# First RMS norms: squares added over the channel tiles on VectorE instead of TensorE, and the four first conditioning units issued back to back

**Profiler page.** One profiled execution on the slowest core, in us unless ns is written; L12 is line 12 of the kernel. 1 busy time (PEld: TensorE's weight loads), 2 busy tenths in 40 slices (PEclk: granted clock), 3 DMA queues, 4 the chain that ended last, 5 costly groups with the idle time before them and its releaser, 6 DMA issues.

```text
span 2031.8 us, 35667 instructions
## 1 busy us (share of the span) xinstructions
PE 1948.3 (96%) x13771; PEld 1881.1 (93%) x13771; DVE 1182.5 (58%) x1881; ACT 802.7 (40%) x1338; POOL 344.1 (17%) x319
## 2 busy tenths in 40 slices
PE   7699999999999999999999989799999999999997
PEld 5699999999999998988899878799999999999997
DVE  5865555555555354566756666755555555655554
ACT  3732322323343244455446554432232322444442
POOL 0322222222100001013113141222222222000000
PEclk9799999999999999999999989899999999999998
DMA  7122222222498785453333423122222221663742
GB/s 279 41 77 84 74 72 76 74 84 74 133 353 288 238 272 182 136 144 84 108 100 104 120 63 94 53 75 72 75 74 84 72 73 56 232 208 124 230 160 94
DMA packets 279190, 255.82 MB, mean 126 GB/s; under 512 B 12770, under 2 KB 224217, under 8 KB 279081
## 3 DMA queue, kind: packets, MB, share of 16 engines
q1 hardware_dynamic: 278925, 254.35, 39.5%
q10 hardware_dynamic: 164, 0.09, 0.0%
HBM read 224.08 MB, written 30.42 MB: 125 GB/s over the span
## 4 chain that ended last, share of the span: by engine, by line
PE 85%; DVE 7%; ACT 4%; issue 2%; POOL 1%; DMA 1%; SPq 0%; DVEq 0%; ACTq 0%; POOLq 0%
PE banks L634 45%; PE banks L670 26%; PE banks L579 9%; PE banks L585 2%; DVE mwl L1434 1%; PE banks L606 1%; ACT mwh L1162 1%; DVE y L395 1%; PE banks L590 1%; DMA xinB<-in_x_prompt 1%; DVE xT L1536 1%; DVE xo L1439 1%; ACT xo L992 0%; PE banks L828 0%; PE banks L823 0%
## 5 line engine op out<-in xcount | busy, mean ns | idle before, releaser
L634 PE MATMUL banks<-xo,woh 128*128 128x272 f32 x4928 | 943.9, 291 | 36.8 <-DVE xo L1439 19.9
L634 PEld LDWEIGHTS banks<-xo,woh 128*128 128x128 f32 x4928 | 783.3, 190 | 39.2 <-issue 20.9
L634 PE MATMUL banks<-xo,wol 128*128 128x272 f32 x2464 | 717.8, 291 | 0.0
L670 PE MATMUL banks<-ahl,woh 128*128 128x384 f32 (+1 forms) x2112 | 516.1, 327 | 0.6 <-DVE wol L1596 0.4
L634 PEld LDWEIGHTS banks<-xo,wol 128*128 128x128 f32 x2464 | 468.7, 190 | 0.0
L670 PEld LDWEIGHTS banks<-ahl,woh 128*128 128x128 f32 x2112 | 370.1, 188 | 13.3 <-issue 12.2
L670 PE MATMUL banks<-ahl,wol 128*128 128x384 f32 (+1 forms) x1056 | 344.0, 326 | 0.0
L1455 DVE TENSOR_TENSOR pp<-pp,banks 128x544 f32<-128x544 f32 x220 | 154.6, 720 | 213.5 <-PE banks L634 213.4
L1596 DVE TENSOR_TENSOR wol<-ws,woh 128x512 fp32r<-128x512 f32 x264 | 182.9, 696 | 140.0 <-ACT woh L1109 139.0
L1109 ACT ACTIVATE woh<-ws 128x512 fp32r<-128x512 f32 x264 | 164.1, 624 | 167.5 <-PE banks L670 167.0
L579 PE MATMUL banks<-hh,mwh 128*128 128x384 f32 (+1 forms) x600 | 206.7, 345 | 11.5 <-DVE mwl L1434 8.0
(11 more groups left out here) (206 smaller groups left out, 1824.0 us busy)
## 6 DMA issues: line engine op xcount, KB each, us to landing
ws<-in_w_ffn_down SPq DMA_DIRECT2D x264, 256.0 KB, 3.4
ws<-in_w_ffn_up SPq DMA_DIRECT2D x88, 512.0 KB, 4.5
aiD<-in_w_ada SPq DMA_DIRECT2D x112, 256.0 KB, 4.6
ws<-in_w_in SPq DMA_DIRECT2D x51, 512.0 KB, 3.8
hidden<-post SPq DMA_DIRECT2D x88, 272.0 KB, 2.6
araw<-hidden SPq DMA_DIRECT2D x88, 192.0 KB, 4.6
ws<-in_w_out SPq DMA_DIRECT2D x24, 512.0 KB, 3.6
ai<-in_w_ada SPq DMA_DIRECT2D x4, 2048.0 KB, 20.0
```

Source lines behind the costliest of these rows:

```text
L634: mm = pe.matmul(out, w[:, s, P * k:P * (k + 1)], x_operand(h, j, x)[:, k, :], start=(k == 0 and a == 0), stop=(k == 3 and a == 2))
L670: mm = pe.matmul(ps[4 * (p % 2) + m][:, 0:n], l[:, down_slot(s), P * m:P * (m + 1)], ahl[:, k, x, 0:n], start=(k == 0 and a == 0), stop=(k ...
```

**Starting point.**

| what | before |
|---|---|
| median of 3 runs | 2033.23 us (2030.52 to 2034.76) |
| profiled execution, its own time | 2033.73 us |
| its span in the trace | 2031.8 us |
| TensorE busy (share of span) | 1948.3 us (96%) |
| VectorE busy | 1182.5 us (58%) |
| ScalarE busy | 802.7 us (40%) |
| GpSimd busy | 344.1 us (17%) |
| granted TensorE clock, mean | 0.981 |

**Task.**

```python
ada = silu(c) @ w_ada + b_ada            # 9 x 1024 conditioning values for each of 9 vectors c
sh1, sc1, g1, ... = split(ada, 9)
h = rms_norm(x, ln1) * (1 + sc1) + sh1   # mean of x*x over the 1024 channels
x = x + 0.5 * g1 * swiglu(h, w_f1_up, w_f1_down)
...                                      # token mixing, then a second FFN, then a last norm
```

**Patch.** The squares of a half are added over the 8 tiles by three VectorE operations (8 tiles to 4, to 2, to 1), in place in `y`; TensorE then takes one sum over the 128 partitions a half. The two additions stand first in VectorE's order. TensorE's conditioning products of units 0 and 1 stand one behind the other ahead of the second half's sum, and each later select stands a unit later. VectorE's scaling of the tiles is distributed differently: five tiles of half 0 ahead of the gain (before: eight, and two of half 1), and five tiles of half 1 behind the first split.

```diff
+            def half_sum(prep):
+                pe.wait_ge(f_add, prep + 1)
+                for t in range(2):
+                    mm = pe.matmul(norm_bank(prep)[:, t, :], ones[:, :], y_tile(prep, 0)[:, t], start=True, stop=True)
+                mm.then_inc(n_ss, 1)
...
-            square_sums(0, 0, KT)
+            half_sum(0)
             pe.wait_ge(s_cs, 2)
             for u in range(AU_FIRST):
-                if u == 1:
-                    square_sums(1, 0, 4)
-                if u:
-                    pe.wait_ge(s_aevc, u)
-                    if u >= 2:
-                        pe.wait_ge(s_ada, u - 1)
+                if u >= 2:
+                    pe.wait_ge(s_aevc, u - 1)
+                    if u > 2:
+                        pe.wait_ge(s_ada, u - 2)
                     ada_select(ps[0], aev0)
-                if u == 1:
-                    square_sums(1, 4, KT)
                 pe.wait_ge(s_ai[u], 16)
                 for k in range(KT):
                     ada_rows(ps[6 + u % 2], k, first_ada(u)[:, k, :]).then_inc(s_apc, 1)
-            pe.wait_ge(s_aevc, AU_FIRST)
-            pe.wait_ge(s_ada, AU_FIRST - 1)
-            ada_select(ps[0], aev0)
+                if u == 1:
+                    half_sum(1)
+            for u in (AU_FIRST - 2, AU_FIRST - 1):
+                pe.wait_ge(s_aevc, u + 1)
+                pe.wait_ge(s_ada, u)
+                ada_select(ps[0], aev0)
...
+            def add_squares(prep):
+                y = y_of(prep)
+                dve.wait_ge(f_sq, KT * (prep + 1))
+                step(dve.tensor_tensor(y[:, 0:2], y[:, 0:2], y[:, 2:4], ALU.add))
+                step(dve.tensor_tensor(y[:, 0:2, 0:2], y[:, 0:2, 0:2], y[:, 0:2, 2:4], ALU.add))
+                dve.tensor_tensor(y[:, 0:2, 0], y[:, 0:2, 0], y[:, 0:2, 1], ALU.add).then_inc(f_add, 1)
+            add_squares(0)
+            add_squares(1)
             ada_sums_of(0)
             norm_factor(0)
-            half_scale(0, 0, 2)
             ada_store_of(0)
-            half_scale(0, 2, 4)
             ada_sums_of(1)
-            half_scale(0, 4, 6)
+            half_scale(0, 0, 3)
             ada_store_of(1)
             ada_sums_of(2)
-            half_scale(0, 6, KT)
+            norm_factor(1)
             ada_store_of(2)
-            norm_factor(1)
             ada_sums_of(3)
-            half_scale(1, 0, 2)
+            half_scale(0, 3, 5)
             ada_store_of(3)
             dve.wait_ge(s_ada, 4)
             norm_coef(0, 1, R_LN1)
-            half_scale(1, 2, KT)
+            half_scale(0, 5, KT)
+            half_scale(1, 0, 3)
             x_low(0, 0)
             w_low((0, 0), 0, 0)
+            half_scale(1, 3, KT)
             x_low(0, 1)
```

More of the change, by code:

```diff
@@ L287, in program @@
         d_m = sem("down_step_done"); s_xacc = sem("residual")
-        f_sq = sem("half_square"); s_cf = sem("norm_gain_ready"); y_k = [sem(f"half{h}_scaled") for h in range(2)]; y_sh = [sem(f"half{h}_shifted") for h in range(2)]; s_ys = sem("samples_shifted")
+        f_sq = sem("half_square"); f_add = sem("half_squares_added"); s_cf = sem("norm_gain_ready"); y_k = [sem(f"half{h}_scaled") for h in range(2)]; y_sh = [sem(f"half{h}_shifted") for h in range(2)]; s_ys = sem("samples_shifted")
         s_T = sem("half_combined"); x_hi = [sem(f"half{h}_high") for h in range(2)]; x_lo = [sem(f"half{h}_split") for h in range(2)]
```

**Estimate beforehand.** The prediction took VectorE to carry the early chain to the gain, with TensorE bounding what follows: 7.6 us earlier less 1.0 us given back is net 6.6 us, 2033.2 - 6.6 = 2026.6 us, between 2023.0 and 2031.5 us.

**Outcome.** New time over old: 0.9978, so close to no change.

| what | before | after |
|---|---|---|
| median of 20 runs | 2033.35 us (2030.52 to 2036.60) | 2028.57 us (2027.37 to 2030.23) |
| profiled execution, its own time | 2033.73 us | 2028.54 us |
| its span in the trace | 2031.8 us | 2026.6 us |
| TensorE busy | 1948.3 us | 1938.0 us |
| VectorE busy | 1182.5 us | 1191.5 us |

The ratio after to before is 0.9978, with a 95% interval of 0.9972 to 0.9984: the medians differ by 4.8 us, and the interval stands for 3.3 to 5.7 us. TensorE's busy time falls by 10.3 us and VectorE's rises by 9.0 us, the additions (2 x 4.44 us) above all; neither number is the gain.

The account below looks back on a forecast made before the run.

Parts of the forecast that it names:

- this mechanism: Start of the kernel: sums of squares leave TensorE, 9.10 us a half ahead of the conditioning products; gain 7.6 us earlier.
- VectorE as the carrier of the chain: From half 1's squares at 25.54 us, VectorE's additions, factors, scalings, copies and stores run to 42.5 us and set the gain.
- 1.5 us allowed for selects: Added to VectorE's 42.5 us for TensorE's selects, putting the gain near 44 us.
- the weights fitted: Conditioning weights: transfers ebb near 39 us and the last unit needs some 4 us after, taken to agree with the gain's place.
- The additions' price: VectorE's added sums of squares: 3808 elements a half, some 4.6 us.
- The give-back: Five scalings, 3.4 us, placed where VectorE had idled 2.39 us ahead of the split at 60.68 us, cost 1.0 us.
- The clock as the strongest way to the other side: TensorE's clock stays at 0.50 through conditioning products and selects; time about 2034.5 us; no chance of its own given.
- the 52 us of that rival: Where the gain would come if half-rate conditioning products and selects became the chain; no chance of its own given.
- Nothing later should eat it: After the first 90 us the net 6.6 us saved survives to the end, because TensorE bounds what follows.

**Why the prediction was right in direction and too large in size.**

The forecast was 2026.6 us, 6.6 us less than before; measured were 2028.57 us and 4.8 us (3.3 to 5.7 us by the interval). The time lies in the range, the forecast saving above the interval. Traced from step to step, the saving was 7.1 us at the norm's gain (`coef`, made when all four units are stored; 7.6 us forecast), 6.0 us at a later pair of splits into high and low parts, 5.8 us at the start of the long stream of up products, 5.4 us at the first down product and 5.2 us at the end of the profiled executions; the medians differ by 4.8 us.

**What made the kernel faster.** In the kernel before, TensorE summed the squares in front of and between the conditioning products. Its chain of waits shows it (start, us, what):

```profile
19.46 9.10 PE banks L606 x32
28.56 1.85 PE banks L585 x16
30.41 3.87 PE banks L606 x16
...
35.07 3.77 PE banks L606 x16
38.84 1.98 PE banks L585 x16
```

That is 16.7 us of sums (line 606; line 585 has the conditioning products) on the chain to the norm's gain; the second half's share is 7.6 us, where the forecast took it for as much as the first half's 9.10 us. The change leaves 3.3 us of sums on TensorE (2.15 + 1.19), none of it on the chain, and the gain, for which all that follows waits, comes at 44.52 us instead of 51.62 us. The forecast had this mechanism and nearly its size (7.6 us; 7.1 us traced). Both parts of the change are needed: with only the units and scalings reordered the kernel took 2032.4 us, with only the sums moved 2032.0 us, against 2033.3 us before in those runs, and neither ratio's interval excludes 1. In the traces, from the end of the second half's squares to the gain, it took 26.1 us before (51.62 - 25.54), 23.4 us with the order alone (47.15 - 23.78), 23.0 us with the sums alone (47.21 - 24.21), and 19.5 us with both (44.52 - 25.02). With the order alone 7.5 us of sums still stood in front of the third unit; with the sums alone each unit still waited for the copy and the select of the one before. In both of these traces one step of the second factor ran beside GpSimd's combinations and took 1.67 us instead of 0.72 us, which the changed kernel escapes as its factor is done before they start.

**The step that failed: VectorE as the carrier of the chain.** The prediction summed VectorE's work from the squares to the gain (42.5 us, then 1.5 us allowed for selects) and held that the weights fitted, with transfers ebbing near 39 us and "some 4 us" for the last unit after that. In the changed kernel the chain starts at that landing, while in the kernel before no product waited for its weights: the fourth unit's weights are there at 36.96 us, and its product (2.60 us), two selects (1.88 us each), a copy and two stores take 7.56 us from there; VectorE idles for 2.37 us meanwhile. Two runs bear on it. Without any additions, 8.9 us of VectorE work less, the gain stood at 44.34 us and the time at 2028.6 us, unchanged, so the additions were not on the chain. With the fourth product fed from weights that were already there (and so without the fourth unit's own values), the gain came at 41.40 us, 17.3 us after the squares' end instead of 19.5 us; the time was 2027.2 us, but its ratio's interval (0.9964 to 0.9985) overlaps that of the change. The sum for VectorE was itself good: from the squares' end to the gain it gave 17.0 us, and that last run, in which VectorE was at work for 16.2 us of the stretch, took 17.3 us. It was the wrong sum to bind the kernel. That the forecast 44 us came within 0.6 us of the traced 44.52 us was luck: the allowance of 1.5 us stood in for a chain that it did not describe.

**The additions' price** was right, 4.6 us a half forecast and 4.44 us measured (2.43 + 1.29 + 0.72). The Trainium skill's "VectorE: DVE Perf Modes", in the section on the TRN2 errata, prices an fp32 tensor_tensor of N elements at (N + 151) cycles of 0.96 GHz, which would be 2.42, 1.29 and 0.72 us; the trace agrees. But the price did not matter, since VectorE had the slack.

**The give-back** was forecast at 1.0 us. From the gain to the pair of splits it took 9.06 us before and 10.14 us after, 1.08 us more, though the five scalings took 3.75 us and not 3.4 us; with all eight scalings of the first half moved ahead of the gain and only two scalings left behind the first split it was 9.09 us again.

**The clock as the strongest way to the other side.** It did fall, to 0.50 from 21 to 28 us and again from 38.1 us on, where the fourth product took 2.60 us (1.92 us at 1.00) and a select 1.88 us (1.06 us): 2.3 us of the 7.56 us behind the landing. The gain stayed far from the 52 us of that rival, but the clock is part of why the landing binds. An estimate from these rows: at 1.00 the chain from the landing would end near 42.2 us (44.52 - 2.3), where VectorE's own work would end too (25.02 + 17.3 = 42.3 us). So the landing held the gain up beyond VectorE's work (44.5 against 42.3 us) only together with the half clock, and no run parts the two cleanly: the fourth product that was fed early also ran at 1.00, and with TensorE's idle time filled so that the clock stayed at 1.00, the durations were met, yet the gain came only 0.43 us earlier, as two of VectorE's scalings met GpSimd's work (2.98 us instead of 1.35 us), and the time did not fall (2029.8 us). The Trainium skill's "TensorE: Matmul & The Clock Gate", Part 1, has the throttled state as the default that activity releases; the trace agrees for the first stretch, in which the clock fell while TensorE idled and came back while it worked.

**"Nothing later should eat it"** missed by about half a microsecond. The long stream of up products began 5.76 us earlier (80.22 us; 85.98 us before). Stretches of the kernel before and of the kernel after (length, PE busy and instructions, PE clock, DMA share, GB/s):

```profile
90.00:92.00 2.00, 2.00 (x15) 0.79 0.00 0
```

```profile
84.00:86.00 2.00, 2.00 (x11) 0.53 0.00 0
```

If the clock went from 0.50 to 1.00 once in each, it rose at 90.8 us before and at 85.9 us after, 4.9 and 5.7 us into the stream. So TensorE worked some 0.8 us longer at half clock, which costs about 0.4 us; the first down product was 5.4 us earlier (540.2 us; 545.6 us before), and the profiled executions differ by 5.2 us. The remaining difference of 0.4 us to the medians' 4.8 us lies within their uncertainty. Why the parts' medians fell by only 0.9 and 1.3 us, when their traced executions lay 2.6 and 3.7 us below the one before, stays open; the one with the sums alone was the fastest of its eleven runs, the one with the order alone 1.2 us below its median.

**What to carry to other kernels.**

When a change takes work off a chain, ask for each input of the last step when it is there at the earliest, transfers included: the new bound is the latest of them plus what still has to follow it, and here it was the landing of weights at 37 us with 7.6 us of products and selects behind it, partly at half clock, so that VectorE's 8.9 us of new work cost nothing. An allowance in a sum should name the step it stands for, as 1.5 us for "selects" hid a different chain. Work that is moved out of a chain has to go into a wait that the trace shows to be long enough; five scalings (3.75 us) put into a 2.39 us wait gave 1.1 us back.

**What the runs showed of the hardware.**

Two of VectorE's fp32 scalings (544 elements, both inputs in SBUF) took 1.35 us alone and 2.98 us while GpSimd added and then subtracted SBUF tensors; three took 1.99 and 3.06 us. Filling TensorE's idle time freed it from the clock and moved VectorE's scalings into just this overlap. The Trainium skill's "SBUF — State Buffer", in its summary of rules, says that a VectorE instruction with two SBUF inputs contends with a GpSimd instruction that reads SBUF; the traces agree.

TensorE's clock was granted at 1.00 from 40 to 50 us of the kernel before, with busy shares of a microsecond between 0.00 and 1.00, but fell to 0.50 in the changed kernel at 38.1 us, while the fourth product ran, after a pause of 1.74 us. In the kernel before it had also fallen at 19.1 us, 0.3 us into a pause, after TensorE had been busy for 11.9 of 12.3 us, mostly turning x. No run here shows what in the work ahead decided that.
